# Late x blocks in the first query quarter's memory, lower bounds spread by one product, own norms by products, and a new order of the work

## The edit

- x blocks 2 and 3 (by order of use) go to the memory that later takes the first quarter of the query weights, so their loads wait for nothing; that quarter is loaded after blocks 2 and 3 have been used.
- The lower bounds are computed on 4 columns with channels on partitions, and a product of ones with a diagonal matrix spreads them to all partitions, in place of arithmetic on 128x512 tiles loaded as rows.
- The own tokens' inverse norms are copied to both halves of the partitions by a product with `pair`, in place of two small transfers for each chunk.
- Block 1 is scaled on VectorE instead of GpSimd, and its forget product has a bank of its own.
- The first three ring buffers lie over the weights of the window queries and of the window keys and values, the next two over w_q; the first gather waits for the window queries of chunk 1 only.
- w_out is loaded in two halves. The loads, and the work of every engine, come in another order; `first_chunk_finish` moves from after slot 68 to after the last slot on VectorE.

The diff, cut to its core:

```diff
+OWN_COL = 500
...
-XBUF = [0, 1, 1, 0, 1, 0, 1, 0]
...
-        tables, ones = sb("tables", [P, 4, P]), sb("ones", [P, 1])
+        tables, ones = sb("tables", [P, 4, P]), sb("ones", [P, P])
...
-        lb2 = sb("lb2", [P, 2, HW])
+        lb, lbc = sb("lb", [P, HW]), sb("lbc", [P, 4, HG])
...
-        rings = [m[:, n * 2 * D:(n + 1) * 2 * D] for m, n in ((pool_mem, 0), (pool_mem, 1), (pool_mem, 2), (pool_mem, 3))]
-        rings.append(pool_mem[:, 3 * chunk:3 * chunk + 2 * D])
+        rings = [pool_mem[:, at:at + 2 * D] for at in (chunk, chunk + 2 * D, 3 * chunk, 0, 2 * D)]
...
+        x_first = wq_a_mem[:].rearrange("p (n c t) -> p n c t", c=DC, t=P)
+        xb = [x2[:, 0], x2[:, 1], x_first[:, 0], x_first[:, 1], x2[:, 1], x2[:, 0], x2[:, 1], x2[:, 0]]
...
-        B_Z, B_I, B_SUF, B_KDV, B_Q, B_S = 0, 1, 2, 3, 6, 7
+        B_I, B_SUF, B_KDV, B_Q, B_S = 1, 2, 3, 6, 7
+        B_Z, B_LB = [0, 6] + [0] * (BLOCKS - 2), 4
...
             def x_block(n):
-                load(x2[:, XBUF[n]], a["xT"][ORDER[n]], x_in[n])
+                if n == 4:
+                    sp.wait_ge(S["z"], 2)
+                    sp.wait_ge(S["i"], 2)
+                elif n == 5:
+                    sp.wait_ge(S["z"], 1)
+                    sp.wait_ge(S["i"], 1)
+                    sp.wait_ge(S["part"], 1)
+                    sp.wait_ge(S["swkv"], 1)
+                elif n == 6:
+                    sp.wait_ge(S["z"], 5)
+                    sp.wait_ge(S["i"], 5)
+                    sp.wait_ge(S["part"], 2)
+                    sp.wait_ge(S["swkv"], 2)
+                elif n == 7:
+                    sp.wait_ge(S["z"], 6)
+                    sp.wait_ge(S["i"], 6)
+                load(xb[n], a["xT"][ORDER[n]], x_in[n])
...
+            def output_weights_in(part):
+                sp.wait_ge(S["ss"], HG if part == 1 else BLOCKS)
+                cs = slice(part * HG, (part + 1) * HG)
+                load(wout[:, cs], a["w_out"][:, cs], L["wsw_in" if part == 1 else "whg_in"])
+
+            def queries_in(unit, lo=0, hi=DC):
+                if unit == 0:
+                    sp.wait_ge(S["z"], 4)
+                    sp.wait_ge(S["i"], 4)
+                elif unit == 1 and lo == 0:
+                    sp.wait_ge(S["suf"], 4)
+                    sp.wait_ge(S["Dp"], HG)
+                    sp.wait_ge(S["kd"], 4)
+                elif unit == 1:
+                    sp.wait_ge(S["stp"], 4)
+                elif unit == 2 and lo > 0:
+                    sp.wait_ge(S["OT"], 1)
+                    sp.wait_ge(S["O"], 1)
+                    sp.wait_ge(S["kdv"], 1)
+                elif unit == 3:
+                    sp.wait_ge(S["part"], 2)
+                elif unit == 6:
+                    sp.wait_ge(S["z"], BLOCKS)
+                elif unit == 7:
+                    sp.wait_ge(S["i"], BLOCKS)
+                load(wq_of[unit][:, lo:hi], a["w_query"][QUARTER[unit]][:, lo:hi], wq_in[unit])
...
             x_block(0)
-            load(g1c[:], a["g1"], L["g1_in"])
-            projection_in(0, "z")
+            gains_in(g1c[:], "g1", "g1_in")
+            projection_in(0, "z", 0)
+            projection_in(0, "z", 1)
+            projection_in(0, "z", 2)
+            x_block(1)
+            projection_in(1, "i", 0)
+            x_block(2)
+            projection_in(0, "z", 3)
+            squares_input(1)
+            gains_in(lbc[:, 0:2].rearrange("p l h -> p (l h)"), "lb_logits", "lb_in")
+            tables_in()
             squares_input(0)
-            x_block(1)
-            projection_in(1, "i")
-            for k in range(2):
-                load(lb2[:, k, :], row(a["hg_lb_logits"][k], HW), L["lb_in"])
-            squares_input(1)
-            load(tables[:].rearrange("p n t -> p (n t)"), a["c_tables"], L["tables_in"])
-            load(levels[T:].rearrange("p n t -> p (n t)"), a["c_levels"], L["tables_in"])
+            projection_in(1, "i", 1)
+            gains_in(sink[:], "c_sink", "sink_in")
+            projection_in(1, "i", 2)
+            gains_in(g2c[:], "g2", "g2_in")
+            projection_in(1, "i", 3)
+            x_block(3)
+            load(w_gate, a["w_gate"], L["gate_in"])
             load(w_q, a["w_q"], L["q_in"])
-            load(w_gate, a["w_gate"], L["gate_in"])
-            squares_input(2)
+            keys_in(0, 12, "sk_in")
             squares_input(3)
             load(w_swq, a["w_swq"], L["swq_in"])
+            squares_input(2)
+            x_block(4)
+            levels_in()
+            gains_in(hgnc[:], "hgn", "g2_in")
             load(w_swkv, a["w_swkv"], L["swkv_in"])
-            own_roots(0)
-            load(sink[:], a["c_sink"], L["sink_in"])
-            for k in range(4, BLOCKS):
-                squares_input(k)
-            sp.wait_ge(S["i"], 2)
-            x_block(2)
+            output_weights_in(1)
+            queries_in(2, 0, 1)
+            alibi_in(0)
+            squares_input(5)
+            squares_input(6)
+            squares_input(4)
+            squares_input(7)
+            output_weights_in(0)
+            x_block(5)
+            queries_in(1, 0, 6)
+            queries_in(1, 6, DC)
+            own_x(0)
             queries_in(0)
-            sp.wait_ge(S["silu"], 1)
-            load(st[:], a["alibi"][0], L["alibi_in"])
-            sp.wait_ge(S["swkv"], 1)
-            x_block(3)
-            load(g2c[:], a["g2"], L["g2_in"])
-            load(hgnc[:], a["hgn"], L["g2_in"])
-            load(xs[0], a["x_own"][0], L["xs_in"])
-            load(iota[:], a["c_iota"], L["iota_in"])
-            load(skT[:, 0:12], a["subkeysT"][:, 0:12], L["sk_in"])
-            sp.wait_ge(S["ss"], BLOCKS)
-            load(wout[:], a["w_out"], L["wout_in"])
-            queries_in(2, 0, 1)
-            sp.wait_ge(S["i"], 3)
-            x_block(4)
-            own_roots(1)
-            sp.wait_ge(S["suf"], 4)
-            sp.wait_ge(S["Dp"], HG)
-            sp.wait_ge(S["kd"], 4)
-            queries_in(1, 0, 6)
-            sp.wait_ge(S["i"], 4)
-            x_block(5)
-            sp.wait_ge(S["stp"], 4)
-            queries_in(1, 6, DC)
-            sp.wait_ge(S["kdv"], 1)
+            gains_in(iota[:], "c_iota", "iota_in")
             queries_in(2, 1, DC)
-            sp.wait_ge(S["part"], 2)
             queries_in(3)
-            sp.wait_ge(S["silu"], 2)
-            load(st[:], a["alibi"][1], L["alibi_in"])
-            sp.wait_ge(S["q_ps"], 3)
-            load(skT[:, 12:16], a["subkeysT"][:, 12:16], L["sk3_in"])
-            sp.wait_ge(S["i"], 5)
-            sp.wait_ge(S["swkv"], 2)
+            alibi_in(1)
+            keys_in(12, 16, "sk3_in")
             x_block(6)
-            sp.wait_ge(S["i"], 6)
             x_block(7)
-            sp.wait_ge(S["z"], BLOCKS)
             queries_in(6)
-            sp.wait_ge(S["f"], BLOCKS)
-            load(xs[1], a["x_own"][1], L["xs_in"])
-            load(gf, a["gf"], L["gf_in"])
-            sp.wait_ge(S["i"], BLOCKS)
+            last_gain_in()
             queries_in(7)
-            sp.wait_ge(S["fin"], 1)
-            for half in range(2):
-                sp.dma_start(a["out"][0:T, half * HW:(half + 1) * HW], xs[0][half * T:(half + 1) * T, :]).then_inc(L["out_sem"], 16)
-            sp.wait_ge(S["fin"], 2)
-            sp.wait_ge(S["fin_b"], 1)
-            sp.dma_start(a["out"][T:, 0:HW], xs[1][0:T, :]).then_inc(L["out_sem"], 16)
-            sp.wait_ge(L["out_sem"], 64)
+            own_x(1)
+            first_chunk_out()
+            second_chunk_out()
...
                     pool.wait_ge(S["vd"], s - RING + 1)
                 elif s == 0:
-                    pool.wait_ge(S["part"], 2)
+                    pool.wait_ge(S["swq"], 2)
                 elif s == 2:
                     pool.wait_ge(S["swkv"], 2)
+                elif s == 3:
+                    pool.wait_ge(S["part"], 2)
...
-            def bounds(step):
-                if step == 0:
-                    dve.wait_ge(L["lb_in"], 32)
-                    s.step(v.tensor_tensor(vp[:], lb2[:, 0, :], lb2[:, 1, :], ALU.max))
-                    s.step(v.tensor_tensor(lb2[:], lb2[:], vp[:].unsqueeze(1).broadcast_to([P, 2, HW]), ALU.subtract))
-                    dve.sem_inc(S["tab"], 1)
-                else:
-                    dve.wait_ge(S["lexp"], 1)
-                    s.step(v.tensor_tensor(vp[:], lb2[:, 0, :], lb2[:, 1, :], ALU.add))
-                    s.step(v.reciprocal(vp[:], vp[:]))
-                    s.step(v.tensor_tensor(lb2[:], lb2[:], vp[:].unsqueeze(1).broadcast_to([P, 2, HW]), ALU.mult))
-                    s.step(v.tensor_scalar(neg_omlb, neg_omlb, -1.0, None, ALU.mult))
-                    dve.sem_inc(S["tab"], 1)
...
+            def logits_lowered():
+
+                dve.wait_ge(L["lb_in"], 16)
+                s.step(v.tensor_tensor(lbc[:, 2], lbc[:, 0], lbc[:, 1], ALU.max))
```

(306 more changed lines are left out.)

676 lines of the change are left out of this document (266 added, 410 removed).

## What the kernel has to compute

```
h = rmsnorm(x, norm1_g);  q, f, i, gate, sw_q, sw_k, sw_v = split(h @ w_in)
lb = softmax(hg_lb_logits, axis=0)[0]          # one lower bound per channel
log_f = logaddexp(log(lb), log1p(-lb) + log_sigmoid(f));  k = (1 - lb) * sigmoid(-f);  v = i
o = rmsnorm(scan(silu(q), k, v, log_f)) * hg_norm_g * silu(gate)
x = x + concat([o, window_attention(sw_q, sw_k, sw_v, sinks)]) @ w_out
h = rmsnorm(x, norm2_g);  q = (h @ peer_wq).reshape(T, 8, 256)
s1, s2 = q[..., :128] @ subkeys[:, 0].T, q[..., 128:] @ subkeys[:, 1].T
idx, gates = top 16 of the sums of top 16 of s1 and top 16 of s2, softmax
y = sum over h, k of gelu(h . u[idx]) * gate * v[idx]       # 8 * 16 = 128 rows for each token
out = rmsnorm(x + y, final_norm_g)
```

## The kernel as it stood

| | before |
|---|---|
| time, median of 3 runs | 580.72 us (578.68 to 582.13) |
| the profiled execution's own time | 580.09 us |
| its span, slowest core (core 6) | 578.3 us (cores: 572.2 to 578.3) |
| busy: PE, DVE, ACT, POOL | 77%, 60%, 39%, 27% |
| DMA moved | 175.20 MB, mean 303 GB/s |
| of that by the gathers' queue | 134.23 MB, 69.2% of 16 engines' span |
| chain that ended last | DMA 43%, PE 23%, DVE 15%, SPq 7%, ACT 6% |

### One profiled run, no edit

How to read it: one execution, slowest core, us unless ns; L and a number is a source line. 1 busy time by engine, 2 the same in 40 slices (tenths; PEclk the granted TensorE clock), 3 DMA queues, 4 the chain that set the end, 5 groups by cost and what they waited for, 6 DMA issues and landing times.

```text
span 578.3 us, 5630 instructions; the slowest of 8 cores (572.2 to 578.3 us)
## 1 busy us (share of the span) xinstructions
PE 447.3 (77%) x1802; PEld 167.2 (29%) x1802; DVE 346.1 (60%) x832; ACT 225.6 (39%) x591; POOL 155.5 (27%) x139
## 2 busy tenths in 40 slices
PE   5799999999997999888776695754755765666574
PEld 2334544556532333322232241310210120110111
DVE  0264268637498678868683678387457537544333
ACT  0233723213537564364564343424232432422223
POOL 0100111011332433332242263533153233332410
PEclk9988989998998999998799896876595595555768
DMA  8999982239999899999999999999999999999993
GB/s 235 331 319 317 320 288 78 84 122 299 315 339 322 267 305 340 340 330 313 339 342 341 340 308 335 340 341 342 334 330 335 342 334 330 343 339 333 343 337 124
DMA packets 26956, 175.20 MB, mean 303 GB/s; under 512 B 3952, under 2 KB 3952, under 8 KB 9392
## 3 DMA queue, kind: packets, MB, share of 16 engines
q0 software_dynamic: 18720, 134.23, 69.2%
q1 hardware_dynamic: 8128, 40.49, 21.4%
q10 hardware_dynamic: 80, 0.13, 0.1%
HBM read 174.31 MB, written 0.52 MB: 302 GB/s over the span
## 4 chain that ended last, share of the span: by engine, by line
DMA 43%; PE 23%; DVE 15%; SPq 7%; ACT 6%; issue 3%; POOL 2%; POOLq 0%; DVEq 0%; ACTq 0%
DMA pool<-peer_uv,rows 30%; SPq L261 7%; DMA wout<-peer_uv,rows 6%; PE ps L1715 6%; DVE pool L769 4%; DMA xblk<-xT 4%; DMA pool<-peer_uv,apart 4%; PE ps L1418 3%; PE ps L1431 3%; PE ps L1672 2%; PE ps L1635 2%; PE ps L1504 1%; ACT L1205 1%; ACT diag L1202 1%; ACT wts L1199 1%
## 5 line engine op out<-in xcount | busy, mean ns | idle before, releaser
L1715 PE MATMUL ps<-pool,diag 128*64 128x512 f32 x384 | 124.2, 730 | 73.3 <-ACT diag L1202 72.7
L378 POOL DMA_INDIRECT pool<-peer_uv,rows x93 | 103.9, 1117 | 210.0 <-PE ps L1715 186.7
L1196 ACT ACTIVATE dots<-dots 128x1 f32<-128x1 f32 x128 | 25.9, 202 | 196.5 <-DVE pool L769 141.8
L769 DVE SCALAR_TENSOR_TENSOR pool<-pool,h 128x1024 f32<-128x1024 f32 x60 | 73.2, 1223 | 42.3 <-DMA pool<-peer_uv,rows 39.7
L1715 PE MATMUL ps<-wout,diag 128*64 128x512 f32 x128 | 55.0, 958 | 38.5 <-ACT diag L1202 38.5
L769 DVE SCALAR_TENSOR_TENSOR pool<-pool,xblk 128x1024 f32<-128x1024 f32 x36 | 44.1, 1225 | 49.0 <-DMA pool<-peer_uv,rows 47.4
L1418 PE MATMUL ps<-wzi,xblk 128*128 128x512 f32 x128 | 65.0, 644 | 7.1 <-DMA wzi<-w_z 7.0
L1715 PEld LDWEIGHTS ps<-pool,diag 128*64 128x64 f32 x384 | 22.3, 153 | 156.5 <-ACT diag L1202 134.8
L1431 PE MATMUL ps<-wzi,xblk 128*128 128x512 f32 x128 | 62.7, 622 | 4.0 <-DMA wzi<-w_i 3.3
L769 DVE SCALAR_TENSOR_TENSOR wout<-wout,xblk 128x1024 f32<-128x1024 f32 x28 | 34.3, 1225 | 38.6 <-DMA wout<-peer_uv,rows 38.6
L378 POOL DMA_INDIRECT wout<-peer_uv,rows x32 | 34.7, 1086 | 55.5 <-PE ps L1715 50.1
(11 more groups left out here) (272 smaller groups left out, 547.8 us busy)
## 6 DMA issues: line engine op xcount, KB each, us to landing
xblk<-xT SPq DMA_DIRECT2D x8, 512.0 KB, 10.3
wout<-x SPq DMA_DIRECT2D x8, 512.0 KB, 29.4
wout<-w_out SPq DMA_DIRECT2D x1, 4096.0 KB, 16.4
wzi<-w_query SPq DMA_DIRECT2D x2, 2048.0 KB, 15.0
wzi<-w_z SPq DMA_DIRECT2D x4, 512.0 KB, 8.1
wzi<-w_i SPq DMA_DIRECT2D x4, 512.0 KB, 15.4
pool<-w_q SPq DMA_DIRECT2D x1, 2048.0 KB, 25.5
pool<-w_gate SPq DMA_DIRECT2D x1, 2048.0 KB, 29.1
```

What stands on the lines that cost most here:

```text
L378: pool.indirect_dma_start(rings[BUFFER[s]], None, a["peer_uv"], bass.IndirectOffsetOnAxis(ap=at, axis=0)).then_inc(uv_in[BUFFER[s]], 16)
L769: v.scalar_tensor_tensor(u[BUFFER[n]], u[BUFFER[n]], 1.0, h2[g], ALU.mult, ALU.mult, accum_out=dots[:, n:n + 1]).then_inc(S["dot"], 1)
L1196: s.step(f(dots[:, n:n + 1], dots[:, n:n + 1], ACT.Gelu))
L1715: done = mm(bank(B_ACC[g])[half * T:(half + 1) * T], diag[:, n % DIAGS], vr[BUFFER[n]][:, half * HW:(half + 1) * HW], start=(m == 0), stop ...
```

## Forecast, written ahead of the run

The prediction took TensorE to bound the kernel until the first gather at 136.1 us and the DMA stream's bytes after it. It summed 580.7 - 4 (start) - 3 (stream) to about 573.5 us, range 563 to 583.

## On the chip

New time over old: 1.0118, so slower.

The changed kernel takes 587.12 us (median of 4 runs, 586.37 to 588.57), the kernel before in the same comparison 580.17 us (578.68 to 582.13): 1.0118 times the time before, 95% interval 1.0071 to 1.0166. It is slower by about 7 us, where 573.5 us was forecast. The profiled execution took 588.57 us.

The account below looks back on a forecast made before the run.

Parts of the forecast that it names:

- The end follows the bytes of the stream: After the first gather at 136.1 us, queues stay 99% busy mostly; bytes unchanged, so only an earlier gather or fewer holes wins.
- The regrouped work among the slots would bring 3 us: Gather stream, 160 to 200 us and nearby: earlier ring slots and finer interleaving may recover 3 us of 3.3 us lost.
- The long wait for the third x block: Before the first gather: removing its 22.81 us wait gains little, since TensorE was busy 23.59 of 25.00 us.
- Interleaving the first two blocks recovers 4 us: TensorE's first 20 us, busy for 10.36: interleaving should recover about 4 us, part of the hole being the first weights' wait.
- The first chunk's finish hides under the last landings: End of the kernel: moving this finish behind the last slot should hide under the last landings; no gain or loss summed.
- The strongest way to slower, 586 us: First query quarter loads later and, with the regrouped slots, comes late: 586 us; slower overall had chance 0.18.

## Looking back

### Why the prediction was wrong

**The main cause of the measured 1.2% is the new order of the work on chunk 1 among the expert rows' slots, most of it between slots 28 and 51: it holds the ring's buffers longer, so the gathers are issued later.** With the old lists of TensorE, VectorE and ScalarE put back behind the first rows, and all else as changed, the ratio to the kernel before was 0.9992 (0.9964 to 1.0021) instead of 1.0118. With the new lists put into the kernel before, one run took 589.04 us beside 575.6 to 576.7. Put back from slot 28 on, the old lists gave 1.0024; put back only from slot 52 on, 1.0113. From slot 28 to slot 64 the gathers took 132.6 us instead of 124.4, before slot 28 they had been ahead, and from slot 64 to the last they took as long (189.1 for 189.6). From the dot product with a row to the gather that reuses its buffer it was 7.4 us on the mean of slots 28 to 50 (6.7 to 7.7 on the single cores), where the kernel before took 5.2 (5.0 to 5.4). The four kernels with old and new lists exchanged fall on the same two sides: 5.2 and 5.3 us with the old lists behind slot 28, 7.2 and 7.4 with the new ones there.

How the order does it can be read from the chain of the kernel after on core 0 (start us, us, what), around slots 31 to 33:

```profile
257.22 0.69 DVE gates_mem L546
257.92 2.29 DVE pool L834 x4
260.20 0.60 DVE levels L552
...
260.90 0.43 DVE gates_mem L558
...
261.35 0.42 DVE gates_mem L559
...
261.97 1.40 PE ps L1480 x2
263.37 3.21 PE ps L1762 x8
```

VectorE takes two landed rows, those of slots 32 and 33 (L834, two instructions each), then carries the total of a block (L558, L559). TensorE has done 3.6 us of the values' product and stands 2.6 us for that carry with its suffix product (L1480); only then does it take the products of slots 31 and 32 (L1762). The dot product with slot 31's row had started at 252.85 us. Until TensorE's products are through, the rows keep their buffers, and GpSimd stands with the next gather (start us, us; in brackets its wait and for what):

```profile
265.55 0.94 POOL L437 DMA_INDIRECT pool<-peer_uv,rows  x1 [10.06 <-PE ps L1762]
```

The lists before had by slot 28 the state steps of blocks 4 and 5 and the third level sum behind them; the new ones still have these to do among slots 28 to 36, beside the values of blocks 6 and 7 in pieces of 2 to 5.4 us. Until slot 56 the ring has 5 buffers, so a slot that is freed late is a gather that is issued late. Freeing slot 31's buffer took 12.5 us from its dot product, slot 43's 11.7 us, where the kernel before took 5.1 and 7.4 us (means of the cores). Between 230 and 345 us core 0 then moved 312 GB/s for 326, in which 4.9 us went (mean of the cores: 317 for 333).

TensorE's clock has a small part at this place. Behind its wait for the carry the products of slots 31 and 32 took 3.1 to 3.7 us on seven cores and 1.94 us on core 3, whose granted clock stayed at 1.00 (0.62 on core 0 between 262.0 and 266.5 us). Core 0 and then core 3:

```profile
263.30 3.28 PE L1762 MATMUL ps<-pool,diag 128*64 128x512 f32 x8
...
259.88 1.94 PE L1762 MATMUL ps<-pool,diag 128*64 128x512 f32 x8
```

Core 3 still held slot 31's buffer for 11.5 us, the others for 12.0 to 13.4, and before it was 4.9 us on core 3; so at this slot the order of the work makes up most of it. How much of the whole loss goes through the clock is open.

Shortening TensorE's stretches alone does not mend it. With most slots between 31 and 44 spread singly between shorter pieces in TensorE's list, and the other two lists as changed, slot 31's buffer was free in 3.8 us and slots 28 to 36 lost almost nothing (28.5 us, for 27.0 before and 37.0 after). But then VectorE stood 12.3 us on core 0 for the suffix products that had been put off, and the kernel took 1.0252 times the time before. Which of the other two lists would have to move with TensorE's was not tried, so what each list costs by itself is open.

**Step by step:**

- *The end follows the bytes of the stream, and a gain must come from an earlier first gather or fewer holes.* The frame was right. The first gather came 1.1 us later on the mean of the cores, and the holes became more.
- *The regrouped work among the slots would bring 3 us, since finer interleaving and earlier ring slots fill the holes at 160 to 200 us.* This is the step that failed: no loss from the new order was put into the sum, and it lost 8.2 us between slots 28 and 64. The order was taken for finer where much of TensorE's list is coarser (groups of 2 to 6 slots, and pieces of up to 5.4 us between them), and no row of the stretch from 230 to 345 us, which ran at 326 GB/s on core 0 and had little to win, was looked at for what it could lose. In 160 to 200 us, where the gain was expected, core 6 moved 308 GB/s for 307. The new ring places did help the first slots: the lead at slot 8 was 4.5 us, and with the old lists and the buffers in their old places slot 8 came 4.4 us later than with the new places, on the same chip (160.5 for 156.1 us). From slot 43 on the lead was gone.
- *The long wait for the third x block lies beside a busy TensorE, so removing it is worth little.* This held. The wait of 22.81 us left the chain, and the first gather came no earlier on the mean of the cores (135.6 for 134.5 us). It came 0.4 us earlier on cores 0 to 3, whose granted clock up to 132 us was 0.98 to 1.00 in both kernels, and 2.6 us later on cores 4 to 7, where it was 0.94 to 0.96 in both. In a set of runs on one chip, with 0.99 to 1.00 on all cores, three kernels with the changed front had it at 132.3 to 133.2 us and the one with the old front at 133.4.
- *Interleaving the first two blocks recovers 4 us of TensorE's hole at the start.* Mis-sized twice. TensorE's waits in the first 45 us shrank by 2.3 us on the mean of the cores (11.2 to 8.9 us), as the waits for the second weights went; the wait for the first weights, which is most of the hole, stayed at 8.6 us. And of these the first gather gained at most 1.1 us, in the set of runs just named, and nothing in the profiles of the kernels before and after. The new order has 3.6 us of window query products of chunk 1 ahead of the first row. In a pair of runs on one chip, with the buffers in their old places too, putting these behind it moved the first gather by 0.7 us, so there they mostly filled waits. In the changed kernel itself TensorE waited for at most 1.4 us between 45 and 130 us on any core, so what they cost there is open.
- *The first chunk's finish hides under the last landings.* Consistent with the runs: from the last gather to the end the cores took 29.2 us before and 28.9 us after on the mean, and the kernel with that finish put back, together with the other old lists from slot 52 on, was no faster (1.0113 for 1.0118).
- *The strongest way to slower, 586 us: the first query quarter lands late, and the regrouped slots come late.* The time was near by luck, as only half of the reason held. The quarter was issued at 112.9 us and landed 13.2 us later on core 6, about 3 us before the product that reads it (129.18 us), and TensorE there had no wait at all between 45 and 142 us. The slots came late.

**Why 4 us on the mean became 8 us on the slowest core.** The mean span of the cores rose by 3.9 us in the profiled runs (575.3 to 579.2), the slowest core's by 8.3, and most of this difference is open. Cores 0 and 1 (the lines of 360 to 370 and 370 to 380 us, core 0 and then core 1, kernel after) show neighbours trading bandwidth:

```profile
360.00:370.00 10.00, 3.88 (x19) 2.45 (x21) 9.61 (x21) 1.10 (x4) 1.73 (x2) 0.75 1.00 379
370.00:380.00 10.00, 9.13 (x50) 3.49 (x46) 7.41 (x27) 5.57 (x19) 4.60 (x5) 0.91 0.50 177
...
360.00:370.00 10.00, 9.98 (x56) 4.78 (x54) 7.77 (x22) 4.20 (x17) 2.45 (x3) 0.77 0.68 220
370.00:380.00 10.00, 4.04 (x16) 1.17 (x14) 3.62 (x14) 6.20 (x14) 3.94 (x4) 0.74 1.01 412
```

While one core's queues are half empty, the other's run above the 337 to 348 GB/s that each had here in the kernel before, with both streaming, up to 412. The pair's sum fell to 599 and 589 GB/s, from 674 and 693 in the kernel before at the same time. The Trainium skill, "HBM Reference", section "Specifications (TRN2)", says that the two cores of a domain share its bandwidth and that one streaming alone measures well above its share; the trace agrees in kind, with 412 GB/s on one core while the other, not idle, moved 177. The cores of a pair ended 7.8 us apart (583.2 and 575.4), where before they were 1.9 us apart. Over the four pairs the difference was 2.5 us before and 7.9 us after on the mean. That the trading causes the larger spread is an inference, and one run speaks against it: with the shorter stretches on TensorE the stream had more holes (290 GB/s between 230 and 345 us on the mean of the cores), and the pairs ended 5.1 us apart.

With the old lists in the changed kernel the mean of the cores was 2.6 us below the kernel before (569.3 for 571.9 us), but the slowest core stood 4.4 us above the mean instead of 2.4, so the metric gained nothing that can be measured.

### What to carry to other kernels

- In a stream that is fed through a short ring, judge a new order by the time from the gather of a row to the reuse of its buffer, slot by slot, and above all in the stretches that run at full rate now: they can only lose.
- With fixed lists on several engines, a piece moved in one list moves the wait to the next engine. Look at who waits for whom across the slots before spreading work on one engine; here the kernel went from 1.0118 to 1.0252 times the time before.
- A long wait in the chain of the kernel before is worth only what its engine's idle time says, and a lead early in the stream is worth nothing if a later stretch hands it back.

### What the runs showed of the hardware

- A core's transfers went up to 412 GB/s while its neighbour moved 177, and each of the two stood at 337 to 348 with both streaming, so a hole in one core's stream is partly used by its neighbour, and the sum of the pair (589 and 599 GB/s with such holes, 674 and 693 without) is the number to watch.
- TensorE's granted clock between 230 and 345 us, on the mean of the cores, was 0.93 in the kernel before, 0.91 and 0.89 with the old lists from slot 0 or 28 on, 0.85 to 0.87 in the three kernels with the new lists up to slot 51, and 0.83 in the slowest. Order and clock changed together in these runs, so they do not tell how much of the loss goes through the clock.
- After 2.3 to 3.4 us in which TensorE had stood still, eight products of 128x512 took 3.1 to 3.7 us on seven cores and 1.94 us on the one whose granted clock stayed at 1.00.
